# Constant matmuls ahead of the first product and of four waits, and one product for the second sliding block's maximum

**Profiler page.** How to read it: one execution, slowest core, us unless ns; L and a number is a source line. 1 busy time by engine, 2 the same in 40 slices (tenths; PEclk the granted TensorE clock), 3 DMA queues, 4 the chain that set the end, 5 groups by cost and what they waited for, 6 DMA issues and landing times.

```text
span 1995.8 us, 36508 instructions
## 1 busy us (share of the span) xinstructions
PE 1924.6 (96%) x14436; PEld 1825.4 (91%) x14436; DVE 1156.3 (58%) x2121; ACT 764.1 (38%) x1466; POOL 1023.2 (51%) x1306
## 2 busy tenths in 40 slices
PE   7899999999999999999998999999999999999999
PEld 7889998888999999999998899988889999999887
DVE  7665576786564666552246654767865656566411
ACT  5465566555223222220134556666552232222100
POOL 7656454453354545544576564544534545545553
PEclk9999999999999999999999999999999999999999
DMA  4212211211232322333232121211111322322332
GB/s 148 75 45 64 64 54 43 63 45 54 64 119 85 104 87 85 96 94 97 86 107 75 43 65 58 60 43 64 45 52 64 129 88 93 96 95 88 103 95 95
DMA packets 44803, 156.32 MB, mean 78 GB/s; under 512 B 5012, under 2 KB 5268, under 8 KB 44504
## 3 DMA queue, kind: packets, MB, share of 16 engines
q1 hardware_dynamic: 44488, 153.75, 24.4%
q10 hardware_dynamic: 144, 0.22, 0.0%
HBM read 149.63 MB, written 4.26 MB: 77 GB/s over the span
## 4 chain that ended last, share of the span: by engine, by line
PE 79%; DVE 12%; ACT 5%; issue 3%; POOL 1%; DMA 0%; DVEq 0%; ACTq 0%; POOLq 0%
PE ps L1350 20%; PE ps L1353 20%; PE ps L1355 20%; PE ps L1581 5%; PE ps L1365 2%; PE ps L1361 2%; PE ps L1369 2%; PE ps L1364 2%; DVE rstd L1684 1%; PE ps L1494 1%; PE ps L1533 1%; DVE osum L1986 1%; DVE ps L1955 1%; PE ps L1539 1%; ACT square L1023 1%
## 5 line engine op out<-in xcount | busy, mean ns | idle before, releaser
L812 POOL TENSOR_TENSOR wl<-raw,wh 128x256 fp32r<-128x256 f32 x1076 | 796.1, 771 | 754.5 <-DVE wh L1663 747.2
L1350 PE MATMUL ps<-xh,wh 128*128 128x264 f32 (+1 forms) x2880 | 811.2, 303 | 16.8 <-DVE wl L1743 9.4
L1353 PE MATMUL ps<-xl,wh 128*128 128x264 f32 (+1 forms) x2880 | 764.1, 285 | 0.0
L1355 PE MATMUL ps<-xh,wl 128*128 128x264 f32 (+1 forms) x2880 | 584.7, 284 | 0.0
L1350 PEld LDWEIGHTS ps<-xh,wh 128*128 128x128 f32 x2880 | 547.0, 190 | 36.8 <-issue 22.3
L1353 PEld LDWEIGHTS ps<-xl,wh 128*128 128x128 f32 x2880 | 547.2, 190 | 17.1 <-issue 9.2
L1355 PEld LDWEIGHTS ps<-xh,wl 128*128 128x128 f32 x2880 | 451.1, 190 | 0.0
L1663 DVE CAST wh<-raw 128x1024 fp32r<-128x1024 f32 x270 | 202.1, 749 | 175.6 <-PE ps L1350 92.5
L1978 DVE TENSOR_TENSOR ps<-ps,cst 128x128 f32<-128x128 f32 (+6 forms) x240 | 75.2, 315 | 153.7 <-PE ps L1539 112.3
L1581 PE MATMUL ps<-pt,vx 128*128 128x512 f32 (+7 forms) x480 | 158.4, 410 | 2.7 <-ACT pt L1267 2.5
L1267 ACT ACTIVATE pt<-ps 128x256 f32<-128x256 f32 (+5 forms) x224 | 77.9, 363 | 102.7 <-DVE ps L1978 101.7
(11 more groups left out here) (192 smaller groups left out, 3407.7 us busy)
## 6 DMA issues: line engine op xcount, KB each, us to landing
raw<-weights SPq DMA_DIRECT2D x270, 512.0 KB, 3.5
h<-tokens SPq DMA_DIRECT2D x4, 528.0 KB, 6.9
h<-tokens SPq DMA_DIRECT2D x8, 264.0 KB, 4.9
residual<-h SPq DMA_DIRECT2D x8, 264.0 KB, 4.6
h<-residual SPq DMA_DIRECT2D x8, 264.0 KB, 5.6
out<-h SPq DMA_DIRECT2D x8, 256.0 KB, 4.4
cst<-constants SPq DMA_DIRECT2D x1, 1048.0 KB
extra<-positions SPq DMA_DIRECT2D x18, 4.1 KB
```

Source lines behind the costliest of these rows:

```text
L812: ins = nc.gpsimd.tensor_tensor(wl[c % SPLIT][:, part], raw[:, c % RAW, part], wh[c % SPLIT][:, part].bitcast(F32), ALU.subtract)
L1350: a = nc.tensor.matmul(out, a_hi, x_hi[:, sl], start=first, stop=False)
L1353: nc.tensor.matmul(out, a_hi, x_lo[:, sl], start=False, stop=False)
L1355: ins = nc.tensor.matmul(out, a_lo, x_hi[:, sl], start=False, stop=last)
```

**Old kernel.**

- time, median of 3 runs: 1996.79 us (1996.41 to 1997.28)
- time of the profiled execution: 1997.64 us
- span of the profiled execution: 1995.8 us
- TensorE busy: 1924.6 us (96%)
- VectorE busy: 1156.3 us (58%)
- GpSimd busy: 1023.2 us (51%)
- ScalarE busy: 764.1 us (38%)
- mean granted TensorE clock: 0.993
- chain that ended last: TensorE 79%, VectorE 12%, ScalarE 5%

**Computes.**

```python
def band(t):                     # keys of one block: meta tokens, the block before, the block itself
    prev = jnp.concatenate([jnp.zeros_like(tr[:, :1]), tr[:, :-1]], axis=1)
    return jnp.concatenate([meta_t, prev, tr], axis=2)
s = jnp.einsum('...qhgd,...khd->...hgqk', qq, kk) * scale - slopes * dist
s = jnp.where(valid, s, -jnp.inf)
p = jax.nn.softmax(jnp.concatenate([s, sink], axis=-1), axis=-1)[..., :-1]
```

**Change tried.** Twenty products of a tile of zeros with itself stand ahead of the first product, and wait only for VectorE's memset of that tile. Ahead of the waits of three NT steps (layer 0 job 11, layer 1 jobs 0 and 11) and one VT step (layer 0, first values) stand 9, 7, 9 and 12 products of the identity with itself, into the PSUM bank that the step writes next; the wait for that bank now comes before them. In the sliding branch the scores of query block 2 for the maximum are made by one product over 272 adjacent key columns, where there were two, over 16 and 256. That concerns eight heads in each of two layers.

```diff
@@ -37,6 +37,8 @@
 OT_RING = 6
 G_RING = 4
 PT_RING = 3
+WARM = 20
+HELD = {("NT", 0, 11): 9, ("NT", 1, 0): 7, ("NT", 1, 11): 9, ("VT", 0, 0): 12}
 
 OFF = np.cumsum([0, 512, 512, 512, 8, 256, 128, 32, 512, 128, 128])
 O_FQ, O_FK, O_FV, O_FF, O_CQ, O_CKV, O_KR, O_SQ, O_SK, O_SV, O_GATE = (int(v) for v in OFF)
@@ -569,6 +571,7 @@
     scores_ready = S("scores_ready")
     scores_masked = S("scores_masked")
     probs_ready = S("probs_ready")
+    zeros_made = S("zero_tile_made")
     product_done = S("product_done")
     meta_scores = S("meta_scores_ready")
     meta_masked = S("meta_scores_masked")
@@ -693,7 +696,9 @@
         if part == "4b":
             return q, [(1 + TH, TH, 0)], cst[:, CC_WIDE + WIDE - TH:CC_WIDE + WIDE]
         n = META + b * P
-        if br == SWA and b > 1:
+        if br == SWA and b == 2:
+            return q, [(1, n, 0)], cst[:, CC_SWM:CC_SWM + SWM]
+        if br == SWA and b > 2:
             return (q, [(1, META, 0), (1 + META + (b - 2) * P, 2 * P, META)], cst[:, CC_SWM:CC_SWM + SWM])
         return q, [(1, n, 0)], cst[:, CC_WIDE + WIDE - n:CC_WIDE + WIDE]
 
@@ -1373,6 +1378,14 @@
                 for name, key in place["before"]:
                     pe.wait_ge(by_name[name].sem, by_name[name].at(l, *key))
 
+            def keep_clock(out, square, n):
+
+                for _ in range(n):
+                    nc.tensor.matmul(out, square, square, start=True, stop=True)
+
+            pe.wait_ge(zeros_made.sem, zeros_made.at())
+            keep_clock(ps[3][:, 0:P], nm0[:, :], WARM)
+
             for l in range(DEPTH):
 
                 two_before = META - 2 if l == DEPTH - 1 else 0
@@ -1445,10 +1458,12 @@
                     elif s[0] in ("VT", "VE"):
                         t, second, place = s[1], s[2], s[3]
                         ready = values_copied if t.kind == "mv" else values_scaled
+                        bank_free(l, place)
+                        bank = banks[place["bank"]]
+                        if (s[0], t.kind, t.m) == ("VT", "fv", 0):
+                            keep_clock(bank[:, 0:P], ident, HELD.get(("VT", l, 0), 0))
                         pe.wait_ge(ready.sem, ready.at(l, t.kind, t.m))
                         pe.wait_ge(zeroed.sem, zeroed.at(l, "values"))
-                        bank_free(l, place)
-                        bank = banks[place["bank"]]
                         c0 = 0 if t.kind == "sv" else 1
                         n_last = META + 1 if t.kind == "sv" else META
                         n = value_sets.index(f"{t.kind}{t.m}") + second
@@ -1496,9 +1511,10 @@
                             ins.then_inc(scores_made.sem, scores_made.tick((l, j, e, part)))
                     elif s[0] == "NT":
                         j, place = s[1], s[2]
-                        pe.wait_ge(max_taken.sem, max_taken.at(l, j, 1, "0"))
                         bank_free(l, place)
                         bank = banks[place["bank"]]
+                        keep_clock(bank[:, 0:P], ident, HELD.get(("NT", l, j), 0))
+                        pe.wait_ge(max_taken.sem, max_taken.at(l, j, 1, "0"))
                         nc.tensor.transpose(bank[:, 0:P], nm0[:, :], ident)
                         for b in range(1, PAIRS):
                             ins = nc.tensor.transpose(bank[0:HD, b * P:(b + 1) * P], nmx[:, b - 1, :], ident)
@@ -1731,7 +1747,7 @@
 
             nc.vector.memset(epsb[:, :], EPS)
             nc.vector.memset(nmx[:, :, :], 0.0)
-            nc.vector.memset(nm0[:, :], 0.0)
+            nc.vector.memset(nm0[:, :], 0.0).then_inc(zeros_made.sem, zeros_made.tick(()))
             nc.vector.memset(ptm[:, :, :], 0.0)
             dve.wait_ge(s_prm, 16)
             for k in range(KD):
```

**Estimate beforehand.** TensorE, busy 96% of the span, was taken to bound most of it. Gains of 1.7 + 3.3 + 2.2 less 0.7 make 6.5 us, giving 1990.3 us, 8 times in 10 between 1985.0 and 1995.5.

**Outcome.** The edit hardly moved the run time (+0.15%).

The kernel after the change takes 2000.07 us (median of 22 runs, 1996.89 to 2002.21); before, 1996.85 us (22 runs, 1995.57 to 1998.32). The ratio is 1.0015, 95% interval [1.0009, 1.0022]: slower by 3 us, where 1990.3 us was forecast.

What follows compares the result with a forecast made beforehand.

Steps and rivals of the forecast that it cites:

- 3.3 us of gain: Behind 474 and 1470 us, tiles ahead of each layer's last job's NT keep the clock up on a full TensorE: 3.3 us for both.
- The overrun ahead of layer 1's first job: Seven held tiles ahead of layer 1's first job make 1.9 us; 0.7 us was charged for overrun.
- The price of a tile: A held tile costs what a transpose of the same shape does, 272 ns; nine make 2.4 us, about the wait.
- The joined product: Sliding branch, query block 2: sixteen matmuls of 16 columns removed at 171 ns, 2.7 us, of which 2.2 us counted.
- The early gains: Zeros at the start shorten slow products by 3 us, VT tiles save 2 us behind 56 us; VectorE leaves 1.7 us.
- The rival that the prediction named: Shifted timing drops the clock at two new places, 3 us each; VectorE absorbs the early gain: about 1997 us; no separate chance.

**Why the prediction was wrong.**

The measured time is 2000.07 us against 1996.85 us before. The main cause is the 25 constant products put ahead of three transposes of the maxima that had nothing to wait for: in the whole change without them the kernel took 1993.69 us, and alone in the kernel before they brought it to 2002.81 us, 5.7 us slower. In the trace they take 2.01, 1.56 and 2.01 us, of which later waits give back 0.5.

**The step that failed: the wait was given to the wrong job.** The prediction saw TensorE at half clock at 474 and 1470 us, behind a wait for VectorE's maxima, took this for the wait of the last job, number 11, and counted 3.3 us of gain for filling it in both layers. The wait is that of job 10. The trace of before had the answer: the last transpose of the maxima started at 1514.5 us, 45 us after the wait, and in layer 0 its counterpart starts at 518.59 us without idle time. There job 11's maxima were ready at 517.45 us, more than a microsecond ahead of the step that reads them. So the tiles were pure added work on a full TensorE, and the 3.3 us of gain turned into 4.0 us of cost. With the same nine tiles moved to job 10, nothing else, the kernel took 1995.08 us, 5.0 us less than the whole change, and 4.0 us of that show in the traces at the two transposes of job 11. This settles the place as the cause.

**The gain itself was sized too high as well.** 3.3 us were counted for keeping the clock up behind both waits. With the tiles in the right place, TensorE gained 0.7 and 0.9 us behind them against the trace of the whole change. The whole change with no tiles at all ahead of these transposes was faster still, 1993.69 us: with the wait empty, the clock fell behind it in layer 1 of that trace but not in layer 0. So these medians show nothing of the 3.3 us; their intervals, about 1.8 us either way, leave room for a part of it.

**The overrun ahead of layer 1's first job** was charged with 0.7 us. There was no wait there either, and the seven tiles took 1.56 us, of which later waits gave back some 0.5, so 1.1 us where 0.7 was charged.

**The price of a tile** was taken from the duration of a transpose, 272 ns. A product of a tile with itself is two matmuls in the trace, 275 ns each, which start 112 ns apart: 0.22 us a tile. The Trainium skill, page "TensorE: Matmul & The Clock Gate", section "Step-by-step: what each phase is for", says that the tail of one matmul overlaps the start of the next, so that a stream costs less than the sum of durations; the trace agrees, 112 ns against 275.

**The joined product** was counted with 171 ns for each of sixteen removed matmuls, 2.7 us, of which 2.2 went into the sum. That is a duration too. In the pair below, the short matmul and the one behind it held TensorE 0.23 us, the joined one 0.12 us, so this join saves 0.1 us. The two traces show 1.2 us for all sixteen, and with the joined product alone the kernel was 0.7 us faster. The kernel before, then the kernel after, around one of them:

```profile
217.03 0.39 PE L1494 MATMUL ps<-xk,xq 128*128 128x16 f32 x2
217.26 0.28 PE L1350 MATMUL ps<-xh,wh 128*128 128x264 f32 x1
```

```profile
217.13 0.29 PE L1509 MATMUL ps<-xk,xq 128*128 128x272 f32 x1
217.25 0.28 PE L1355 MATMUL ps<-xh,wh 128*128 128x264 f32 x1
```

**The early gains** were held to be mostly lost on VectorE, with 1.7 of 5 us counted. That they would be lost was right, but the first engine to take them was GpSimd. The zeros win 2.7 us by 16 us, but TensorE then waits 1.64 us for GpSimd's part of a split chunk at 17.1 us and 1.36 us instead of 0.58 us for VectorE's sums of squares, and goes on at 24.55 us instead of 24.57; with the zeros alone the kernel took 1996.9 us against 1997.13. The twelve tiles ahead of the first values' transpose stand in a wait of 3.3 us (the prediction had 2 to 3); with them alone the kernel was 0.9 us faster, with no fall of the clock at 56 us in that trace.

**The rival that the prediction named**, two new falls of the clock at 3 us each, is not the cause. The profiled executions before and after have seven stretches at half clock each, and the mean granted clock was 0.994 over the 22 runs after, 0.993 over 28 runs of the kernel before. After the change the clock is at half behind a wait at 30 us. It is so too in traces of kernels without the zeros (the joined product alone, the tiles ahead of the transposes alone), where it takes the place of the fall at 56 us and TensorE is level with the kernel before by 62 us.

**Where the forecast would have stood** with these sizes: 0.2 + 0.9 + 0.7 us gained and 5.7 us lost is 3.9 us slower, against 3.2 measured.

**What to carry to other kernels.**

Before filling a wait, find the very instruction that waits: count the starts of its line in the timeline up to the wait and look for the idle time at that instance, since one line can stand for 24 steps of which a few wait. Work that is put ahead of a step without a wait costs its issue time on the engine that bounds, less what later waits give back (here 5.1 of 5.6 us). Before counting a fall of the clock as a gain to be had, look in more than one execution whether it comes each time. Price an added or removed matmul by the distance of starts in a stream, not by its duration, and follow an early gain to the next wait before counting it.

**What was unexpected of the hardware.**

The same wait is not followed by the same clock in every execution. Behind job 10's wait in layer 0, of 2.6 to 2.7 us, TensorE ran at a granted 0.50 before the change and at 1.00 in the run without tiles ahead of these transposes, with nothing in the wait in either. The Trainium skill, page "TensorE: Matmul & The Clock Gate", section "Loop structure matters more than you think", has the matmul behind a wait for a DMA run cold in its example of a bad loop. The trace of before agrees behind a wait for VectorE (2.59 us idle, then 0.50), the other run does not.

At 302 us, a place that the change does not touch, the half clock was longer before than after, and TensorE gained about 1.6 us there between the two traces. So the span of a single trace of this kernel can differ by more than a microsecond where nothing was changed, and the 22 runs after the change spread over 5.3 us. Time and clock go together: in 28 runs of the kernel before, at a mean granted clock of 0.991 to 0.995 and 1994.1 to 1999.05 us, the time falls by about 1.1 us for each 0.001 of clock, an estimate by a straight line through these runs.
